# Output stage: x with position kept in DRAM, h2T written in place, eight up units among the last tiles

### What does this kernel compute?

```python
xs = x_sample + _grid_posemb(2048)[None]
...
mixed = jax.nn.sigmoid(ga) * (hm @ w_br_m) + jax.nn.sigmoid(gb) * (fr @ w_br_f)
x = _layernorm(ALPHA * x + g1 * (mixed @ w_out), ln1_g, ln1_b)
h = _layernorm(x) * (1.0 + sc2) + sh2
u = h @ w_up                                   # (B,T,2*D_FF)
up = jnp.pad(u, ((0, 0), (1, 1), (0, 0)))
u = up[:, :-2] * w_conv[0] + up[:, 1:-1] * w_conv[1] + up[:, 2:] * w_conv[2] + b_conv
val, gate = jnp.split(u, 2, axis=-1)
y = (jax.nn.silu(gate) * val) @ w_down
x = _layernorm(ALPHA * x + g2 * y, ln2_g, ln2_b)
```

### Which lines change?

`x` plus position is made once in DRAM: ScalarE's queue copies `xs` to `x0_d` in head 1, and GpSimd's queue adds the position table to it with accumulating transfers in head 2. The output stage works in three slots of 128x2048 that hold x, the residual, x1n and x1 in turn; gate and residual are made per bank (the gate in PSUM), on six banks instead of four; the sum with `l1b` moves from VectorE to GpSimd; `xn` has one buffer instead of two and `mixt` two instead of three; `h2T` is written by ScalarE straight into the tiles that the up projection reads. The merge's end is waited for per block of 512 tokens. Eight up units (j = 0, both parts, blocks 0 to 3) are issued among the second norm and the transposes of the last two tiles. The up and down projections' buffers are laid out anew.

```diff
     x1_d = dscr("x1_d", [TOK, D])
-    h2T_d = dscr("h2T_d", [KC, 128, TOK], BF16)
+    x0_d = dscr("x0_d", [2048, D])
...
+    def x0_rows(i):
+        return x0_d[i * 128:(i + 1) * 128, :] if i < 16 else xp[(i - 16) * 128:(i - 15) * 128, :]
...
+                if h == 2 and n < 16:
+                    hold.wait_ge(*L_xc.of(15))
+                    g.dma_start(out=x0_rows(n), in_=posemb[n * 128:(n + 1) * 128, :], accum_op=ALU.add,
+                                max_dma_last_dim=8192).then_inc(
+                        *L_xa.up(n, 16))
...
+                if h == 1 and n < 16:
+                    act.dma_start(out=x0_rows(n), in_=x_rows(n)).then_inc(*L_xc.up(n, 16))
...
+    xn6 = nc.alloc_sbuf_tensor_at("xn6_over", [128, D], BF16, offset=wbr_at + 4096)
+    mxt = [nc.alloc_sbuf_tensor_at("mxt_over%d" % b, [128, KC, 128], BF16, offset=at) for b, at in
+           enumerate((after_l1g, wbr_at))]
...
+    slot_at = [pers_mark, pers_mark + 8192, tm_at]
+    slots = [nc.alloc_sbuf_tensor_at("slot_over%d" % b, [128, D], F32, offset=at) for b, at in enumerate(slot_at)]
+    g1bc = nc.alloc_sbuf_tensor_at("g1bc_over", [128, D], F32, offset=pers_mark + 16384)
...
+    h2T = [nc.alloc_sbuf_tensor_at("h2T_over%d" % tb, [128, KC, 512], BF16, offset=hT_at + tb * 16384) for tb in range(5)]
...
+    def load_x(sp, hold, i):
+        if i == 2:
+            hold.wait_ge(*V.of(("mx", 79)))
+        if i >= 3:
+            hold.wait_ge(*X1O[i % 3].of(i - 3))
+            hold.wait_ge(*S.of(("xn6", i - 3)))
+        sp.dma_start(out=slots[i % 3][:], in_=x0_rows(i)).then_inc(*X6[i % 3].up(i, 16))
...
+            if n == 20:
+                sp.dma_start(out=g1bc[:], in_=g_scr[0, 0].partition_broadcast(128)).then_inc(*L_g1.up(0, 16))
+            if n == 40:
+                hold.wait_ge(*L_xa.of(15))
+                load_x(sp, hold, 0)
+            if n == 50:
+                load_x(sp, hold, 1)
...
+    def mix_landed(hold, tb):
+
+        n = 15 * 5 + tb
+        hold.wait_ge(*MXO[n % 2].of(n))
+        hold.wait_ge(*MXO[(n - 1) % 2].of(n - 1))
...
+    def y1_bank(i, cb4):
+        return (i * 4 + cb4) % 6
...
+        def load_mx(i):
+            if i == 1:
+                hold.wait_ge(*P.of(("mf", 74)))
             if i >= 2:
+                hold.wait_ge(*P.of(("y1", i - 2, 3)))
+            mix_landed(hold, i // 4)
+            sp.dma_start(out=mxt[i % 2][:], in_=mixT_d[:, :, i * 128:(i + 1) * 128].rearrange("k p t -> p k t")).then_inc(
+                *MXI[i % 2].up(i, 16))
...
+        for t in range(NT):
+            if t == 15:
+                hold.wait_ge(*V.of(("rr", 15)))
+                sp.dma_start(out=g1bc[:], in_=g_scr[0, 1].partition_broadcast(128)).then_inc(*L_g1.up(1, 16))
+            if ok(t + 2):
+                load_mx(t + 2)
             if ok(t + 3):
+                load_x(sp, hold, t + 3)
...
+        for i in range(NT):
+            hold.wait_ge(*L_l1b.of(0))
+            hold.wait_ge(*V.of(("x1g", i)))
+            g.tensor_tensor(out=slots[i % 3][:], in0=slots[i % 3][:], in1=l1b[:], op=ALU.add).then_inc(*G.up(("x1", i)))
+            hold.wait_ge(*G.of(("x1", i)))
+            g.dma_start(out=x1_d[i * 128:(i + 1) * 128, :], in_=slots[i % 3][:]).then_inc(*X1O[i % 3].up(i, 16))
+            if i == NT - 2:
+                for n in range(2):
+                    load_wu(g, hold, n)
...
+    def pe_h2(pe, hold, i):
+
+        hold.wait_ge(*S.of(("xn6", i)))
+        for hb in range(2):
+            if i > 0:
+                hold.wait_ge(*S.of(("h2", i - 1, hb)))
+            else:
+                hold.wait_ge(*V.of(("tm", 79)))
+            for q in range(8):
+                k = hb * 8 + q
+                tr = pe.transpose(PSB[6 + hb][:, q * 128:(q + 1) * 128], xn6[:, k * 128:(k + 1) * 128], ident[:])
+            tr.then_inc(*P.up(("tr6", i, hb)))
...
+            hold.wait_ge(*MXI[i % 2].of(i))
...
+                n, b = i * 4 + cb4, y1_bank(i, cb4)
+                hold.wait_ge(*L_wout.of(cb4))
+                if n >= 6:
+                    hold.wait_ge(*V.of(("res", (n - 6) // 4, (n - 6) % 4)))
...
+        for i in range(NT):
+            y1(i)
+            if ok(i - 2):
+                pe_h2(pe, hold, i - 2)
...
+    def dve_h2_stats(dve, hold, i):
+
+        if i >= 1:
+            hold.wait_ge(*S.of(("xn6", i - 1)))
+        hold.wait_ge(*G.of(("x1", i)))
+        dve_stats(dve, hold, slots[i % 3], 1, i, "var6b")
...
+        for i in range(NT):
+            slot = slots[i % 3]
+            hold.wait_ge(*L_g1.of(cnd(i)))
+
+            def gate(cb4):
+                sl, bank = slice(cb4 * 512, (cb4 + 1) * 512), PS[y1_bank(i, cb4)]
+                hold.wait_ge(*P.of(("y1", i, cb4)))
+                return dve.tensor_tensor(out=bank[:, :], in0=bank[:, :], in1=g1bc[:, sl], op=ALU.mult)
+
+            def residual(cb4):
+                sl, bank = slice(cb4 * 512, (cb4 + 1) * 512), PS[y1_bank(i, cb4)]
+                hold.wait_ge(*X6[i % 3].of(i))
+                hold.wait_ge(*V.of(("g1y", i, cb4)))
+                dve.scalar_tensor_tensor(out=slot[:, sl], in0=slot[:, sl], scalar=ALPHA, in1=bank[:, :], op0=ALU.mult,
+                                         op1=ALU.add).then_inc(*V.up(("res", i, cb4)))
+
+            gate(0).then_inc(*V.up(("g1y", i, 0)))
+            for cb4 in range(1, 4):
+                gate(cb4).then_inc(*V.up(("g1y", i, cb4)))
+                residual(cb4 - 1)
+            V.mark(("rr", i))
+            residual(3)
...
+            dve_stats(dve, hold, slot, 0, i, "var6")
+            if i >= 1:
+                dve_h2_stats(dve, hold, i - 1)
+            hold.wait_ge(*S.of(("x1n", i)))
+            hold.wait_ge(*L_l1g.of(0))
+            dve.tensor_tensor(out=slot[:], in0=slot[:], in1=l1g[:], op=ALU.mult).then_inc(*V.up(("x1g", i)))
...
+    def act_xn(act, hold, i):
+
+        hold.wait_ge(*V.of(("var6b", i)))
+        if i >= 1:
+            hold.wait_ge(*P.of(("tr6", i - 1, 1)))
+        else:
+            hold.wait_ge(*P.of(("mf", 79)))
+        act_norm(act, hold, 1, slots[i % 3], xn6, ("xn6", i))
+
+    def act_h2(act, hold, i):
+        c, tb, x = cnd(i), i // 4, (i % 4) * 128
+        for hb in range(2):
+            hold.wait_ge(*P.of(("tr6", i, hb)))
+            for q in range(8):
+                k = hb * 8 + q
+                act.activation(out=h2T[tb][:, k, x:x + 128], in_=PSB[6 + hb][:, q * 128:(q + 1) * 128], func=AF.Identity,
+                               bias=modT[:, 48 + k, c:c + 1], scale=modT[:, 64 + k, c:c + 1]).then_inc(*S.up(("h2", i, hb)))
...
+        for i in range(NT):
+            hold.wait_ge(*V.of(("var6", i)))
+            act_norm(act, hold, 0, slots[i % 3], slots[i % 3], ("x1n", i))
+            if ok(i - 1):
+                act_xn(act, hold, i - 1)
+            if ok(i - 2):
+                act_h2(act, hold, i - 2)
...
+        hold.wait_ge(*S.of(("h2", NT - 1, 1)))
+        hold.wait_ge(*P.of(("tr6", NT - 1, 1)))
+        hold.wait_ge(*G.of(("x1", NT - 1)))
+        hold.wait_ge(*V.of(("var6b", NT - 1)))
...
+    UP = [(0, part, tb) for part in range(2) for tb in range(4)] + [(0, part, 4) for part in range(2)]
...
+    def up_bank(s):
+        return (2, 3, 4, 5, 0, 1, 2, 3)[s] if s < 8 else (6, 7, 4, 5, 0, 1, 2, 3)[s % 8]
...
-        out_over(hold)
-        for tb in range(5):
-            sp.dma_start(out=h2T[tb][:], in_=h2T_d[:, :, tb * 512:(tb + 1) * 512].rearrange("k p t -> p k t")).then_inc(
-                *H2[tb].up(0, 16))
+        x1_stored(hold)
...
+        if n < 2:
+            hold.wait_ge(*P.of(("y1", NT - 1, 0)))
+        if n == 2:
+            out_over(hold)
+        g.dma_start(out=wus[q][:], in_=w_up[part * 22 + jp2]).then_inc(*WU[q].up(n, 16))
...
+    def pe_step(pe, hold, s):
+        j, part, tb = UP[s]
+        b, n = up_bank(s), (j // 2) * 2 + part
+        if s < 8:
+            if s < 6:
+                hold.wait_ge(*V.of(("res", (74 + s) // 4, (74 + s) % 4)))
+            else:
+                hold.wait_ge(*V.of(("conv", conv_last(s - 6))))
+            for hb in range(2):
+                hold.wait_ge(*S.of(("h2", tb * 4 + 3, hb)))
+        elif s < 10:
+            out_over(hold)
+        else:
+            hold.wait_ge(*V.of(("conv", conv_last(s - 8))))
+        hold.wait_ge(*WU[n % NWU].of(n))
...
+        for s in range(len(UP)):
+            pe_step(pe, hold, s)
+            if s == 1:
+                pe_h2(pe, hold, NT - 2)
+            if s == 5:
+                pe_h2(pe, hold, NT - 1)
...
+        for s in range(len(UP)):
+            act_mid(act, hold, s)
+            if s == 1:
+                act_h2(act, hold, NT - 2)
+            if s == 2:
+                act_xn(act, hold, NT - 1)
+            if s == 5:
+                act_h2(act, hold, NT - 1)
...
+        for s in range(len(UP)):
+            dve_conv(dve, hold, s)
+            if s == 1:
+                dve_h2_stats(dve, hold, NT - 1)
```

(101 more changed lines are left out.)

314 lines of the change are left out of this document (96 added, 218 removed).

### What did one profiled run look like?

How to read it: one execution, slowest core, us unless ns; L and a number is a source line. 1 busy time by engine, 2 the same in 40 slices (tenths; PEclk the granted TensorE clock), 3 DMA queues, 4 the chain that set the end, 5 groups by cost and what they waited for, 6 DMA issues and landing times.

```text
span 5074.2 us, 65261 instructions; the slowest of 8 cores (5036.9 to 5074.2 us)
## 1 busy us (share of the span) xinstructions
PE 4424.8 (87%) x24246; PEld 2238.4 (44%) x24651; DVE 2286.1 (45%) x4582; ACT 1149.3 (23%) x1975; POOL 330.7 (7%) x348
## 2 busy tenths in 40 slices
PE   1148999899998995997883999999999998999998
PEld 1125446465474553443341444444444443444443
DVE  0863322322322313655782555555555554221444
ACT  0001323323324211003562322222222222000000
POOL 1310000000000000002320000000000000000000
PEclk9999999999999998998996999999999999999999
DMA  9532633624516426555765332323332333636653
GB/s 168 193 104 50 95 61 68 95 49 78 99 26 103 67 61 160 151 136 187 223 187 147 71 66 56 70 59 70 71 69 53 69 85 107 216 122 215 217 195 112
DMA packets 278985, 561.93 MB, mean 111 GB/s; under 512 B 65936, under 2 KB 201488, under 8 KB 251280
## 3 DMA queue, kind: packets, MB, share of 16 engines
q0 software_dynamic: 48720, 226.58, 24.1%
q1 hardware_dynamic: 217424, 300.48, 19.3%
q10 hardware_dynamic: 12528, 30.68, 1.7%
HBM read 599.07 MB, written 155.76 MB: 149 GB/s over the span
## 4 chain that ended last, share of the span: by engine, by line
PE 75%; DMA 9%; DVE 8%; issue 2%; POOL 2%; ACT 2%; SPq 1%; another core or an unknown queue 1%; DVEq 0%; ACTq 0%; POOLq 0%
PE ps L1773 28%; PE ps L1925 15%; PE ps L693 9%; PE ps L1430 5%; PE ps L719 5%; DMA sg_d<-sgs 3%; PE ps L747 3%; PE ps L798 3%; PE ps L672 3%; DMA wbuf<-w_ada 2%; DVE stats L1585 2%; POOL xt L1534 1%; DMA pt<-posemb 1%; DMA wad<-w_ada 1%; DVE x1t L1617 1%
## 5 line engine op out<-in xcount | busy, mean ns | idle before, releaser
L1773 PE MATMUL ps<-h2T,wu 128*128 128x512 bf16 x6899 | 1518.0, 380 | 59.2 <-DMA h2T<-h2T_d 51.8
L1773 PEld LDWEIGHTS ps<-h2T,wu 128*128 128x128 bf16 x7040 | 689.8, 98 | 887.1 <-issue 60.7
L1925 PE MATMUL ps<-wd,zb 128*128 128x512 bf16 x3449 | 759.2, 380 | 22.4 <-DMA zb<-z_d 16.3
L693 PE MATMUL ps<-hT,wbuf 128*128 128x512 bf16 x2480 | 598.2, 394 | 14.1 <-ACT sgs L881 6.8
L1787 ACT ACTIVATE cbuf<-ps,cvT 128x512 f32<-128x512 f32 x440 | 341.4, 776 | 1056.6 <-PE ps L1773 1056.6
L1925 PEld LDWEIGHTS ps<-wd,zb 128*128 128x128 bf16 x3520 | 344.9, 98 | 436.7 <-issue 23.8
L1810 DVE SCALAR_TENSOR_TENSOR cbuf<-ps,cvT,cbuf 128x511 f32<-128x511 f32 x352 | 263.6, 749 | 522.4 <-ACT cbuf L1787 522.4
L693 PEld LDWEIGHTS ps<-hT,wbuf 128*128 128x128 bf16 x2560 | 252.6, 101 | 300.0 <-issue 52.1
L1560 PE MATMUL ps<-wout,mxt 128*128 128x512 bf16 x1251 | 287.0, 389 | 21.1 <-DMA mxt<-mixT_d 18.4
L719 PE MATMUL ps<-hT,wbuf 128*128 128x512 bf16 x1243 | 284.1, 383 | 12.9 <-DVE kT L828 10.7
L1813 DVE SCALAR_TENSOR_TENSOR cbuf<-ps,cvT,cbuf 128x511 f32<-128x511 f32 x352 | 264.1, 750 | 37.7 <-DVE cbuf L1810 1.4
(11 more groups left out here) (224 smaller groups left out, 3965.0 us busy)
## 6 DMA issues: line engine op xcount, KB each, us to landing
zb<-z_d SPq DMA_DIRECT2D x80, 704.0 KB, 6.7
wu<-w_up POOLq DMA_DIRECT2D x44, 1024.0 KB, 8.8
xt<-xs SPq DMA_DIRECT2D x32, 1024.0 KB, 6.5
pt<-posemb SPq DMA_DIRECT2D x32, 1024.0 KB, 8.8
wbuf<-w_in POOLq DMA_DIRECT2D x32, 1024.0 KB, 11.3
wad<-w_ada POOLq DMA_DIRECT2D x64, 512.0 KB, 6.3
z_d<-zs SPq DMA_DIRECT2D x44, 640.0 KB, 4.1
wdb_d<-w_down POOLq DMA_DIRECT2D x44, 512.0 KB, 11.3
```

The lines of the kernel that those rows point to most:

```text
L693: mm = pe.matmul(PS[b][:, :], lhsT=wb[:, k, one["jj"] * 128:(one["jj"] + 1) * 128], rhs=hT[:, k, one["tb"] * 512:(one["tb"] + 1) * 512], s ...
L1773: mm = pe.matmul(PS[b][:, :], lhsT=wus[n % NWU][:, k, (j % 2) * 128:(j % 2 + 1) * 128], rhs=h2T[tb][:, k, :], start=(k == 0), stop=(k == K ...
L1925: mm = pe.matmul(PS[bk][:, :], lhsT=zb[u % 2][jp][:, jl, ti * 128:(ti + 1) * 128], rhs=wd[jp][:, jl, qq * 512:(qq + 1) * 512], start=(jg = ...
```

### What were the times without the change?

| What | Value |
|---|---|
| median of 3 runs | 5078.38 us (5067.36 to 5545.94) |
| profiled execution, slowest of 8 cores | span 5074.2 us (its own time is this span; cores 5036.9 to 5074.2) |
| TensorE matmul busy | 4424.8 us, 87% |
| VectorE busy | 2286.1 us, 45% |
| ScalarE busy | 1149.3 us, 23% |
| GpSimd busy | 330.7 us, 7% |
| TensorE busy in 1600 to 1700 us (a head) | 88.00 us of 100 |
| DMA engines' mean busy share in the same stretch | 0.71 |
| one 128x2048 position add on GpSimd | 4.52 us |
| one 128x2048 product, sum or residual on VectorE | 2.3 us |
| one pass of statistics over 2048 columns on VectorE | 2.5 us and about 0.6 us of small calls |

### What did the forecast say?

Between merge and up projection the prediction took a per-tile round of several engines, then a drain with TensorE idle, as the bound. Start, tiles, drain and transfers: 5078 - 14 - 16 - 82 + 12 = 4978 us, range 4942 to 5035.

### Faster or slower?

New time over old: 1.0111, so slower.

The changed kernel takes 5141.26 us (median; 5134.01 to 5148.24), the kernel before 5086.66 us in the same comparison: ratio 1.0111, 95% interval 1.0076 to 1.0147. It is slower by 1.1%. The profiled execution has a span of 5135.6 us, 61.4 us more than before.

A forecast was written before the change was run, and what follows sets the result against it.

The forecast's parts named there:

- The start: Last merge sum to first output matmul: tile 0 of mixT loads four merge steps earlier, 14 us off.
- The tiles: Output matmuls, 20 tiles: mixT's load behind the xn wait sets 16.5 to 17.5 us a tile, 16 us off.
- The drain: Last output matmul to up stage at full rate: h2T in place and eight units run meanwhile, 82 us off.
- The transfers: Heads 1 and 2: 16 copies and 16 accumulating transfers share engines and GpSimd's queue with weight loads, 12 us added.
- The way in which it would end slower: Head 2: slow accumulating transfers hold every weight load behind them in GpSimd's queue, costing over 112 us; 5110 us.

### Why was the prediction wrong?

The forecast was a gain of 100 us, to 4978; the kernel became 55 us slower, 5141.26 against 5086.66. The main cause is one term: the 32 added DRAM transfers (16 copies of x, 16 accumulating ones of the position) were charged 12 us and cost 162 us. Without them the same kernel has a span of 4973.6 us, with them 5135.6. The gains that were forecast came to 103 us of 112, and the merge gave 11.9 us more, which was not forecast. That the sum is so near is in part luck: one of its three terms gave 2 us instead of 16, and the other two 5 us more than forecast.

- The start, forecast at 14 us: from the last merge matmul to the first output matmul 18.8 us became 1.3, a gain of 17.5. The load of mixT per block of 512 tokens did what it was expected to do.
- The tiles, forecast at 16 us: the output matmuls stretched over 356.4 us before and 354.4 after, a gain of 2. The reason given was the right one (the mixT load is issued behind the x load's wait for `xn`), and the pace was at the upper end of the forecast 16.5 to 17.5 us a tile or just above it: 34.6 to 36.2 us for two tiles, 17.3 to 18.1 for one, where 17.0 had been put into the sum. One pair of tiles took 42.4 us, because the gate row of the context tokens is reloaded into the single `g1bc` buffer between tiles 15 and 16 (a load of 10.0 us); the prediction had no term for that stop. With the transfers moved elsewhere the 20 tiles took 353.2 us, and with the x loads also issued by ScalarE and nothing else changed 321.2.
- The drain, forecast at 82 us: from the last output matmul to the last up matmul 1615.7 us became 1531.8, a gain of 83.9.
- The transfers, charged at 12 us: this is the step that failed. The prediction put it so: the transfers "share engines and GpSimd's queue with the weight loads of a stage where TensorE is over 88% busy". It weighed them as a share of bandwidth beside loads that are prefetched, and gave no row for the 12 us. What they met were stores that something waits for. ScalarE has two buffers for the merge gates and waits until the store of 128 KB has landed; in head 1 that wait rose from 45.8 to 135.2 us, in head 2 from 25.4 to 195.0, and single stores took up to 36 us. TensorE needs other evictions of the same ScalarE: its waits for ScalarE rose from 9.6 to 65.3 us in head 1 and from 10.2 to 84.4 in head 2. Standing more, it was also granted less clock: its matmuls in these two heads were busy 681.6 us at a mean granted clock of 0.90 and 0.86, against 650.5 us at 0.98 and 0.97 for the same number of matmuls with the transfers moved elsewhere. The head with the copies grew by 68.0 us and the head with the accumulating transfers by 112.5.
- The way in which it would end slower was named, and its time, 5110 us, was nearer than the forecast; but its reason was GpSimd's queue alone. With only the copies, which ScalarE issues, head 1 took 412.4 us, as with both: there the queue is not what makes them cost. In head 2, where the accumulating transfers do stand in GpSimd's queue, TensorE waited 17.9 us more for weight loads, of the 112.5 by which the head grew; so the reason named was a small part. A slower end deserved more weight: the trace before already had 151.7 us of ScalarE waiting for these stores over the kernel, at a DMA share of 0.5 to 0.7 in the heads' stretches with gates.

Why a store takes so long is shown in part. Each copy went out as 16 packets of 65,536 bytes, and one of these held a DMA engine for 5.0 us (median, 3.6 to 20.4); a store's packets have 1024 bytes. Cut into 2 KB pieces, the same copies let a store land after 5.3 us (median) instead of 9.2, and left ScalarE waiting 8.4 us for stores in head 1 instead of 135.2. That fits small packets of a store waiting behind large ones of the copy, but the run does not isolate it: the cut also put a copy on 4 DMA engines instead of 16, and ScalarE stood 145.8 us in issuing the pieces, during which stores landed. For head 2 the size of the packets is no answer: the accumulating transfers go in packets of 8192 bytes, a size that the weight loads beside them have too, and what the trace shows there is DMA engines busy 0.97 of the time. The Trainium skill, in *DMA: Bandwidth & Descriptors*, section "Queues, rings and completion order", says that an engine takes the queues in turn and finishes a whole packet before it goes to the next queue; the shorter landing, 5.3 us beside 9.2, is in line with it. The same page, under "Issuing engines are not separate DMA queues", says that issuing from several engines saves only issue time since all use the same engines; here ScalarE's copies delayed SyncE's stores, from 45.8 to 126.4 us of waiting, which agrees. Small pieces, cut in this way, were no remedy: the issue of a copy then held ScalarE for 8.9 us instead of 0.5, TensorE waited 167.9 us for weight loads in head 2 instead of 26.4, and the kernel took 5233 us. With the copies alone, in 8 KB pieces on two DMA engines, one issue held ScalarE for 15.7 us, and head 1 took 574.5 to 581.1 us on the four cores that can be compared, against 394.8 to 413.9 with large packets.

That it is the place and not the volume is shown by the run with the same 32 transfers of the same size in the stretches where q, k and v are projected and no gate is stored: the two stretches of a head's length that hold the 16 accumulating ones took 344.7 and 348.8 us, where they took 344.6 and 349.0 before the change, and the kernel 4971.7 us, where it took 4975.2 and 4984.4 without any transfer and the kernel before 5073.4 and 5075.2. What makes the place cheap is not separated: no store is waited for there, and the DMA engines were also less busy beforehand (0.15 of the time against 0.5 to 0.7). So the change with its transfers put there is about 2% faster than the kernel before (one execution), and 2.7% (0.9731, 0.9679 to 0.9783) with the x loads also taken out of SyncE's queue.

Open: how much of head 1's 68.0 us is due to the large packets and how much to the occupancy of the DMA engines, which a cut that keeps a copy on 16 engines would show, and whether the copies cost something where they were moved to: the time from the start to head 1's load of `wo` (after its q, k and v are projected), which holds all the moved copies, has a median over the eight cores of 833.8 and 826.9 us in the two runs with moved transfers, and of 821.8 without transfers.

### What carries over to other kernels?

A background transfer is not priced by the bandwidth left over alone, but by what waits for a DMA while it runs: look in the list of waits for engines that wait on stores from a shallow ring of buffers, and take a stretch where there are none and the DMA engines are idle. Before cutting a transfer into small pieces, look at which dimension comes outermost and measure the time to issue them. When an unchanged stage grows after a change elsewhere, divide the span at fixed marks first; it took one table to see that the stages from the merge on had gained 115 us. And a queue that issues loads in order carries every wait of one load into the next: moving one load to another engine's queue was worth 32 us of 353.

### What did the runs show of the hardware?

- A DRAM to DRAM copy of 1 MB, contiguous, goes out in 16 packets of 65,536 bytes (and 16 of 4 bytes) and takes ScalarE 0.5 us to issue; its median landing was 10.3 us in a busy head, and one packet held an engine for 5.0 us there and for 3.1 us in the stretches without stores.
- The same copy in 512 pieces of 2 KB, outermost dimension 4, went to 4 DMA engines and took 8.9 us (up to 37.4) to issue; in 128 pieces of 8 KB, outermost dimension 2, it went to 2 engines and took 15.7 us (up to 41.2). ScalarE did nothing else meanwhile.
- The same 16.78 MB kept the engines busy for 22.0% of 413 us (91 us of all 16) in 64 KB packets, for 11.7% of 449 us (53 us) in 2 KB packets and for 7.4% of 575 us (43 us) in 8 KB packets. A DMA share is not to be read as bytes moved.
- An accumulating transfer of 1 MB from GpSimd landed after 24.3 us (median, 15.0 to 39.6) in a busy head, in 2 KB pieces after 30.5 us (11.8 to 64.9).
- In a stretch without waited-for stores a DMA share of 0.69 left TensorE at 99.8 us busy of 100, at a granted clock of 1.00.
